# Projection and index scores of a decoder step: from two stages in turn to one stage, tile by tile

## The chip, the cores and the metric

The kernel runs on 1 core of one Trainium2 chip. TensorE (PE) multiplies, ScalarE (ACT) and VectorE (DVE) empty PSUM and work on rows, GpSimd (POOL) works on rows and issues its own DMAs, SyncE (SP) issues the other DMAs. The five engines run their own instruction streams and meet at semaphores. The metric is the device time of one execution in microseconds; lower is better.

## The reference

One layer of a decoder with 1024 prompt tokens and 8 sample tokens, width 1024. Only the parts that the change touches are shown: the projection of x, the index scores that pick keys, and the gates that use x again.

```python
z = x @ w_in
q, k, v, qi, ki, wi, u, vb, ga, gb = jnp.split(z, offsets, axis=-1)
q, k = rope_partial(q), rope_partial(k)            # 8 heads of 64 each
qi, ki = rope_partial(qi), rope_partial(ki)        # 4 index heads of 64, one index key of 64
ga, gb = sigmoid(ga + gate_bias[0]), sigmoid(gb + gate_bias[1])

# index_scores, over all visible keys (prompt: causal; sample: 2048 cached keys and its own)
dots = einsum('bthd,bsd->bths', qi, ki)
scores = einsum('bths,bth->bts', relu(dots), wi) * scale
_, idx = top_k(scores, 256)                        # then sparse attention over the chosen keys
mix = einsum('gts,bcsgd->bctgd', tril(w_spatial), layer_norm(vb))
merged = ga * (attn_out @ w_branch_a) + gb * ((u * mix) @ w_branch_b)
```

Outputs are y, k, v and ki of prompt and sample, and the sample's normalised vb rows. All work is float32.

## The kernel before

Tokens lie in 9 tiles of 128: tiles 0 to 7 are the prompt, tile 8 holds the 8 sample tokens and padding. The kernel is a row of blocks (stages). Each block ends for all engines before the next begins, and each engine works through the order written for it.

1. `project`. For each tile, 4 groups of columns (`cols`: q 512, k 512, index queries, key and weights 324, v 512) are made in PSUM banks `acc`, 8 matmuls (one per chunk k of the 1024 rows of `w_qkvi`) for each group (L160 in the first tile, where chunk after chunk arrives, L171 in the others). In the profile a float32 matmul is two MATMUL rows. ACT copies to `z` (L196 to L204), DVE rotates (L219 to L226), PE transposes `z` into three banks (L179, 11 transposes), and DVE copies these to `qT`, `kT` and `qkiT`. x comes tile by tile into three buffers. Meanwhile POOL gathers the cached index keys of the sample tokens: a loop reads a page number into a register and issues a DMA of one page (32 KB) into `kidx` (L109, L111), 128 times in two loops of 64. Nothing in this block waits for `kidx`.
2. `index_scores`. For tiles 2 to 7 and each of 4 heads, PE makes dots of depth 64 (L325), ACT takes the relu (L356), DVE weighs and adds them up in `score` (L390, L393) and caps them (L398). Then come the dots of the sample tokens with all of `kidx` (L334), with their own keys (L338), their relu (L360), and the weighing by a matmul (L344), copied by ACT to `score_s` (L365).
3. `choose_keys_and_gate`. DVE searches 7 thresholds by 31 rounds of counting (L736) and marks the chosen keys; `placed` is signalled by L785. Beside it PE makes u and v of each tile from x again (L551, weights `w_uv`), mixes (L567) and transposes (L575) them, and then makes the gates in 24 pieces (L594), for which all of x is loaded a third time, as `x_all`, into the space of `w_uv`. Before the last 6 pieces PE waits for `placed` and transposes (L607).
4. `attend` (L938 makes logits of two heads at a time, L1012 the weighted sum of the sample tokens), `merge_and_route`, `experts`, `finish`.

Of the kernel before, what the change touches and what calls it, by code (L numbers as in the profile page):

```python
# [63 lines left out]
def project(nc, ins, outs, keep):  # L64

    with nc.cleanup_on_exit(), ExitStack() as ctx:
# [6 lines left out]
        w = sb("w_qkvi", [P, KC, W_QKVI])  # L73
        x = [sb(f"xT{j}", [P, KC, P]) for j in range(BUFS)]
        z = [sb(f"z{j}", [P, ZW]) for j in range(BUFS)]
        rot = sb("rot", [P, TILES, 2, ROT_HALF])
        tmp = sb("rope_tmp", [P, 4, ROPE_HEADS, ROT_HALF])
        ident = keep["ident"]
        acc = [ctx.enter_context(nc.psum_tensor(f"acc{b}", [P, 512], F32)) for b in range(4)]
        turned = [ctx.enter_context(nc.psum_tensor(f"turned{b}", [P, 512], F32)) for b in range(3)]  # L80

        cols = [(0, AW), (AW, 2 * AW), (IDX0, W_QKVI), (2 * AW, 3 * AW)]

        x_in = [sem(f"x_in{j}") for j in range(BUFS)]
        w_in = [sem(f"w_in{k}") for k in range(KC)]
        const_in = sem("const_in")
# [5 lines left out]
        stored = [sem(f"stored{j}") for j in range(BUFS)]  # L92
        dve_step = sem("dve_step")
        table_in = sem("table_in")
        kidx_in = sem("kidx_in")

        block = ctx.enter_context(nc.Block())
        iters = TILES // BUFS

        @block.gpsimd  # L100
        def _(pool):


            pool.dma_start(keep["table"][:], ins["page_table"]).then_inc(table_in, 16)
# [8 lines left out]
            pool.wait_ge(kidx_in, 16 * N_SAMPLE * PAGES)  # L113

        @block.sync
        def _(sp):
            for k in range(KC):
                if k == 0:
                    sp.dma_start(x[0][:], ins["x_tiles"][0]).then_inc(x_in[0], 16)
                sp.dma_start(w[:, k, :], ins["w_qkvi"][k]).then_inc(w_in[k], 16)  # L120
                if k in (KC - 2, KC - 1):
                    sp.dma_start(x[k - KC + 3][:], ins["x_tiles"][k - KC + 3]).then_inc(x_in[k - KC + 3], 16)
# [4 lines left out]
            def store_and_reload(i, reload):  # L127
                for j in range(BUFS):
                    t = i * BUFS + j

                    sp.wait_ge(roped, t + 1)
                    sp.dma_start(outs["k_all"][bass.ds(t, 1)], z[j][:, AW:2 * AW]).then_inc(stored[j], 16)
                    sp.dma_start(outs["kidx_all"][bass.ds(t, 1)],
                                 z[j][:, (ROPE_HEADS - 1) * HD:ROPE_HEADS * HD]).then_inc(stored[j], 16)
                    sp.wait_ge(acc_read, t * 5 + 10)
                    sp.dma_start(outs["v_all"][bass.ds(t, 1)], keep["v"][:, bass.ds(t, 1), :]).then_inc(stored[j], 16)

                    if reload:
                        sp.wait_ge(acc_full, t * 4 + 4)
                        sp.dma_start(x[j][:], ins["x_tiles"][bass.ds(t + BUFS, 1)]).then_inc(x_in[j], 16)  # L140

            with sp.Fori(0, iters - 1) as i:
                store_and_reload(i, True)
            store_and_reload(iters - 1, False)
            for j in range(BUFS):
                sp.wait_ge(stored[j], 48 * iters)

        @block.tensor
        def _(pe):
            def tiles(i, first):  # L150
                for j in range(BUFS):
                    t = i * BUFS + j
                    pe.wait_ge(x_in[j], i * 16 + 16)
                    if first and j == 0:

                        pe.wait_ge(acc_read, 5)
                        for k in range(KC):
                            pe.wait_ge(w_in[k], 16)
                            for b, (c0, c1) in enumerate(cols):
                                mm = nc.tensor.matmul(acc[b][:, 0:c1 - c0], x[j][:, k, :], w[:, k, c0:c1],  # L160
                                                      start=(k == 0), stop=(k == KC - 1))
                                if k == KC - 1:
                                    mm.then_inc(acc_full, 1)
                        pe.wait_ge(const_in, 32)
                    for b, (c0, c1) in enumerate(cols):
                        if first and j == 0:
                            break
# [1777 lines left out]
```

## Time and profile before

| | |
|---|---|
| median of 3 runs | 1654.87 us (1654.83 to 1655.9) |
| the profiled execution | 1650.59 us, its span 1649.0 us |
| PE busy | 1448.3 us, 88% of the span |
| DVE busy | 748.8 us, 45% |
| POOL busy | 324.2 us, 20% |
| ACT busy | 296.1 us, 18% |
| mean granted clock of TensorE | 0.933 of full speed |

The span is the time between the first and the last instruction of the profiled execution; 1.6 us of its time lie outside. Busy shares are averages over stages with different limits, so that the change has to be read in the stages that it touches, which are the first three. A clock of 1.00 in a row is 2.4 GHz, 0.50 is 1.2 GHz.

### The profile page before, as it was taken

The numbers are of one execution on the slowest core, as the hardware profiler recorded it, in microseconds if no ns is written. First come the engines' busy times: TensorE is split into PE (matmuls) and PEld (weight loads), VectorE is DVE, ScalarE is ACT, GpSimd is POOL, SyncE is SP. The second block draws the span as 40 slices with busy tenths as digits, with TensorE's granted clock in tenths as the row PEclk, the third lists the DMA queues.
The fourth block names the chain that finished last, engine by engine and source line by source line (L and its number), as shares of the span: only waits on it lengthen the run. The fifth ranks groups of instructions, "written<-read, shape, count | busy, mean of one in ns | idle before, by whom it ended". The sixth has DMA issues, their size and how long they took to land. (4 is left out here: it accounts for less than half of the span.)

```text
span 1649.0 us, 17911 instructions
## 1 busy us (share of the span) xinstructions
PE 1448.3 (88%) x5557; PEld 801.4 (49%) x5557; DVE 748.8 (45%) x1669; ACT 296.1 (18%) x622; POOL 324.2 (20%) x381
## 2 busy tenths in 40 slices
PE   7999997799959999998998899997399999999800
PEld 3555454244436666665776564554244444444300
DVE  0011115498888889632659433556211111111166
ACT  0010103121221111111664100000011111111122
POOL 3333300032310001001351000111111111111139
PEclk9999997899979999998999999998599999999955
DMA  7121100310041111201331492000289899899254
GB/s 258 59 75 48 60 21 9 148 42 29 22 167 66 58 66 58 98 26 44 91 103 52 165 356 116 26 26 39 71 321 342 339 352 342 345 345 343 104 192 154
DMA packets 63101, 230.05 MB, mean 140 GB/s; under 512 B 14970, under 2 KB 28282, under 8 KB 53698
## 3 DMA queue, kind: packets, MB, share of 16 engines
q1 hardware_dynamic: 46002, 191.28, 31.4%
q0 software_dynamic: 17040, 38.00, 6.7%
q8 instruction: 35, 0.57, 0.1%
q14 instruction: 24, 0.20, 0.0%
HBM read 197.77 MB, written 39.86 MB: 144 GB/s over the span
## 5 line engine op out<-in xcount | busy, mean ns | idle before, releaser
L594 PE MATMUL ps_gate<-arena,w_gate 128*128 128x344 f32 x768 | 230.0, 457 | 6.9 <-DMA arena<-in_x_all 6.9
L1615 PE MATMUL main_ps_experts<-w_gate_up,main_e_rowsT 128*128 128x512 f32 x512 | 227.3, 597 | 1.2 <-DVE main_e_rowsT L1687 1.2
L171 PE MATMUL acc<-w_qkvi,xT 128*128 128x512 f32 (+1 forms) x512 | 201.0, 553 | 0.0
L594 PEld LDWEIGHTS ps_gate<-arena,w_gate 128*128 128x128 f32 x768 | 145.6, 191 | 85.2 <-DMA arena<-in_x_all 6.0
L736 DVE TENSOR_SCALAR_CACHE_REDUCE spare<-score,bound 128x384 bf16<-128x384 f32 (+2 forms) x198 | 174.2, 942 | 15.7 <-DVE bound L762 15.4
L1615 PEld LDWEIGHTS main_ps_experts<-w_gate_up,main_e_rowsT 128*128 128x128 f32 x512 | 95.6, 192 | 110.3 <-issue 110.3
L171 PEld LDWEIGHTS acc<-w_qkvi,xT 128*128 128x128 f32 x512 | 96.7, 190 | 98.6 <-issue 88.0
L551 PE MATMUL ps_gate<-arena 128*128 128x512 f32 x288 | 128.3, 604 | 11.0 <-DMA arena<-in_w_uv 6.7
L1334 PE MATMUL ps_merge<-w_o,mergedT 128*128 128x512 f32 x288 | 130.9, 614 | 2.9 <-DVE mergedT L1398 1.5
L1642 PE MATMUL main_ps_experts<-w_down,main_hiddenT 128*128 128x512 f32 x256 | 115.3, 593 | 0.5 <-ACT main_hiddenT L1667 0.5
L1692 DVE TENSOR_TENSOR main_hidden<-main_hidden,main_ps_experts 128x256 f32<-128x256 f32 x32 | 13.5, 421 | 220.7 <-ACT main_hidden L1662 220.7
L551 PEld LDWEIGHTS ps_gate<-arena 128*128 128x128 f32 x288 | 54.8, 193 | 79.6 <-issue 71.8
L111 POOL DMA_DIRECT2D kidx<-in_kidx_pool x128 | 66.3, 518 | 134.3 <-issue 134.3
L1334 PEld LDWEIGHTS ps_merge<-w_o,mergedT 128*128 128x128 f32 x288 | 55.8, 196 | 72.2 <-issue 67.9
L1599 POOL DMA_INDIRECT pair_out<-main_result,entries x32 | 31.9, 996 | 291.6 <-DVE main_result L1699 282.1
L219 DVE TENSOR_TENSOR rope_tmp<-z,rot 128x168 f32<-128x168 f32 x9 | 3.0, 333 | 175.4 <-ACT wi L201 175.4
L718 POOL TENSOR_TENSOR made<-made 128x344 f32<-128x344 f32 x24 | 23.7, 989 | 274.5 <-ACT made L687 274.5
L736 DVE TENSOR_SCALAR_CACHE_REDUCE spare<-score_s,bound 8x2049 bf16<-8x2049 f32 x33 | 77.0, 2334 | 0.0
L1642 PEld LDWEIGHTS main_ps_experts<-w_down,main_hiddenT 128*128 128x128 f32 x256 | 46.2, 190 | 47.1 <-issue 46.4
L1699 DVE COPY main_result<-main_ps_experts 128x512 f32<-128x512 f32 x32 | 22.1, 692 | 89.9 <-PE main_ps_experts L1642 89.9
L1325 PE MATMUL ps_merge<-attnT,w_a 128*128 128x344 f32 x192 | 58.4, 468 | 3.3 <-PEq L815 3.3
L594 PE MATMUL ps_gate<-gmT,w_gate 128*128 128x344 f32 x192 | 59.4, 452 | 0.0
(244 smaller groups left out, 1676.7 us busy)
## 6 DMA issues: line engine op xcount, KB each, us to landing
w_gate_up<-in_w_gate_up SPq DMA_DIRECT2D x32, 2048.0 KB, 8.9
w_down<-in_w_down SPq DMA_DIRECT2D x32, 1024.0 KB, 11.8
w_gate<-in_w_gate SPq DMA_DIRECT2D x8, 1280.0 KB, 6.0
f_part<-pair_out SPq DMA_DIRECT2D x16, 512.0 KB, 4.8
w_qkvi<-in_w_qkvi SPq DMA_DIRECT2D x8, 930.0 KB, 13.3
xT<-in_x_tiles SPq DMA_DIRECT2D x9, 512.0 KB, 4.3
arena<-in_x_tiles SPq DMA_DIRECT2D x9, 512.0 KB, 3.4
h_rows<-in_x_rows SPq DMA_DIRECT2D x9, 512.0 KB, 6.0
```

Source lines behind the costliest of these rows:

```text
L111: pool.dma_start(keep["kidx"][odd * HD:(odd + 1) * HD, bass.ds(n * P, P)], ins["kidx_pool"][bass.ds(page, 1)]).then_inc(kidx_in, 16)
L171: mm = nc.tensor.matmul(acc[b][:, 0:c1 - c0], x[j][:, k, :], w[:, k, c0:c1], start=(k == 0), stop=(k == KC - 1))
L551: mm = nc.tensor.matmul(ps[:, b, :], x[j][:, k, :], w_uv[:, k, b * GW:(b + 1) * GW], start=(k == 0), stop=(k == KC - 1))
L594: mm = nc.tensor.matmul(ps[:, SETS[at % 2][which], 0:n], w_gate[j][:, which * KC + k, :], right[:, k, c0:c0 + n], start=(k == 0), stop=(k ...
L718: nc.gpsimd.tensor_tensor(m[:, 1, 0:n], m[:, 1, 0:n], m[:, 2, 0:n], ALU.mult).then_inc(multiplied, 1)
L736: V.tensor_scalar(waste[0:n, at - width:at], s, column(bound, g), None, compare, ALU.add, accum_out=column(number, g)).then_inc(taken, 1)
L1325: mm = nc.tensor.matmul(ps[:, 3 + n % 3, 0:width], w_a[:, k, blk * P:(blk + 1) * P], attnT[:, k, c0:c0 + width], start=(k == 0), stop=(k = ...
L1334: mm = nc.tensor.matmul(ps[:, c, :], mergedT[:, k, t * P:(t + 1) * P], w_o[:, k, c * 512:(c + 1) * 512], start=(k == 0), stop=(k == KC - 1))
L1599: pool.indirect_dma_start(out=scratch["pair_out"].rearrange("c n d -> (c n) d"), out_offset=bass.IndirectOffsetOnAxis(ap=entries[:, r:r + ...
L1615: mm = nc.tensor.matmul(ps[:, GU, :], rowsT[j][:, k, :], w_gu[jw][:, k, :], start=(k == 0), stop=(k == KC - 1))
L1642: mm = nc.tensor.matmul(ps[:, 4 + 2 * j + c, :], hiddenT[j][:, k, :], w_dn[jw][:, k, c * 512:(c + 1) * 512], start=(k == 0), stop=(k == F ...
L1699: nc.vector.tensor_copy(result[j][:, 512:D], ps[:, 5 + 2 * j, :]).then_inc(down_dve, 1)
```

## The change

- `project` and `index_scores` become one block, `project_and_score`, written out without loops. Between the column groups of a prompt tile, PE makes transposes of the tile before and dots of a tile before (`unit_at`), two heads at a time, one from rows 0 to 63 of the array and one from rows 64 to 127.
- The sample tile comes first, beside tile 0: the 4 column groups of 32 tokens go to 4 groups of columns of the array (output rows 0, 32, 64, 96 of one bank).
- The gathered index keys lie in two buffers of 32 pages (each 2 sample tokens) and no longer in one of 128 pages. The dots of the sample tokens are made in 4 parts, at the places `dots_at`; PE waits there for the 32 gathers of the part, and POOL waits before part 2 and part 3 until the buffer has been used.
- x is loaded once and stays in `x_all` until the gates. v is no longer kept: it is stored, and loaded again in the next block.
- `w_uv` is loaded in the new block already: four chunks into the space of the gathered keys (`early`), four into that of `w_qkvi` (`front`) after the last projection. The gate weights for the first pieces are loaded at the start of the next block.

```diff
-            half_pages = N_SAMPLE // 2 * PAGES
-            for odd in range(2):
-                with pool.Fori(0, half_pages) as n:
-                    page = pool.value_load(keep["table"][0:1, bass.ds(n + odd * half_pages, 1)],
-                                           min_val=0, max_val=ins["kidx_pool"].shape[0] - 1)
-                    pool.dma_start(keep["kidx"][odd * HD:(odd + 1) * HD, bass.ds(n * P, P)],
-                                   ins["kidx_pool"][bass.ds(page, 1)]).then_inc(kidx_in, 16)
+            for i in range(PAIRS):
+                if i >= 2:
+                    pool.wait_ge(few_dots, i - 1)
+                for odd in range(2):
+                    with pool.Fori(0, PAGES) as n:
+                        page = pool.value_load(table[0:1, bass.ds(n + (odd * PAIRS + i) * PAGES, 1)],
+                                               min_val=0, max_val=ins["kidx_pool"].shape[0] - 1)
+                        pool.dma_start(kidx[i % 2][odd * HD:(odd + 1) * HD, bass.ds(n * P, P)],
+                                       ins["kidx_pool"][bass.ds(page, 1)]).then_inc(kidx_in[i % 2], 16)
...
+        unit_at = {(4, g): g for g in range(4)}
+        unit_at |= {(t, 1 + p): units.index((t - 1, p)) for t in range(5, NT) for p in range(2)}
+        dots_at = {(1, 3): 0, (2, 0): 1, (2, 2): 2, (3, 0): 3}
...
+            def few_dot(i):
+                if i == 0:
+                    pe.wait_ge(diag_ready, 4)
+                    pe.wait_ge(acc_read, AFTER_FEW + 5)
+                pe.wait_ge(kidx_in[i % 2], 16 * PIECE_PAGES * (i // 2 + 1))
+                for c in range(4):
+                    mm = nc.tensor.matmul(ps[0:BH, DOT + c, :], qi_diag[:, i * BH:(i + 1) * BH],
+                                          kidx[i % 2][:, c * 512:(c + 1) * 512], start=(i == 0), stop=(i == PAIRS - 1))
+                mm.then_inc(few_dots, 1)
...
+            first_tiles()
+            for t in range(1, NT):
+                for g in range(4):
+                    make(t, g)
+                    if (t, g) == TURN_FEW:
+                        turn_few()
+                    if g == 0:
+                        turn(t - 1)
...
+                    if (t, g) in dots_at:
+                        few_dot(dots_at[t, g])
...
+                    if (t, g) in unit_at:
+                        score_dots(unit_at[t, g])
+            turn(NT - 1)
+            for n in range(len(units) - 2, len(units)):
+                score_dots(n)
...
-            sp.wait_ge(uv_full, TILES * 2)
-            for k in range(KC):
-                sp.dma_start(x_all[:, k, :], ins["x_all"][:, k, :]).then_inc(x_all_in[k], 16)
```

POOL's program for the gather, from the program's order. A row is an instruction; L109 reads the page number, L111 is the DMA, the rest is the loop. Before, each of the two loops reads:

```order
L108 ISA
L109 TENSOR_LOAD page_table
L109 ISA x2
L111 ISA
L111 DMA kidx<-in_kidx_pool 64x128
L108 REGISTER_ALU
L108 COMPARE_AND_BRANCH
```

After, the fifth and sixth of eight loops of 16, the fifth behind POOL's first wait for PE:

```order
L149 UNCONDITIONAL_BRANCH [waits few_dots]
L149 ISA
L150 TENSOR_LOAD page_table
L150 ISA x2
L152 ISA
L152 DMA early<-in_kidx_pool 64x128
L149 REGISTER_ALU
L149 COMPARE_AND_BRANCH
```

The body of the loop has the same instructions; what is added is the wait and six more loop heads.

PE at the end of tile 2 and in tile 3 of the projection. Before (the loop over tiles; every tile reads so):

```order
L171 MATMUL acc<-w_qkvi,xT 128x512 [waits acc_read]
L171 MATMUL acc<-w_qkvi,xT 128x512 x7
L169 REGISTER_ALU
L171 MATMUL acc<-w_qkvi,xT 128x324 [waits acc_read]
L171 MATMUL acc<-w_qkvi,xT 128x324 x7
```

After (L229 projects, L247 transposes, L271 is the dots of the sample tokens with gathered keys):

```order
L271 MATMUL ps_front<-early,qi_diag 32x512 [waits kidx_in0]
L271 MATMUL ps_front<-early,qi_diag 32x512 x3
L229 MATMUL ps_front<-front,x_all 128x512 [waits acc_read]
L229 MATMUL ps_front<-front,x_all 128x512 x7
L229 MATMUL ps_front<-front,x_all 128x512 [waits acc_read,x_in3]
L229 MATMUL ps_front<-front,x_all 128x512 x7
...
L271 MATMUL ps_front<-early,qi_diag 32x512 [waits kidx_in1]
L271 MATMUL ps_front<-early,qi_diag 32x512 x3
L229 MATMUL ps_front<-front,x_all 128x512 [waits acc_read]
L229 MATMUL ps_front<-front,x_all 128x512 x7
```

The dots with gathered keys stood behind all projections (L334) and now stand inside them: part 2 before the last group of tile 2, part 3 before the second group of tile 3, each with a wait for its gathers. All of tiles 3 to 7 after that place is queued behind it.

## Rows read from the trace of the kernel before

**Rows 1.** Busy time of each engine in the first two blocks.

```profile
core 0: us, PE busy (x) PEld busy (x) DVE busy (x) ACT busy (x) POOL busy (x), PEclk, DMA share, GB/s
0.00:249.00 249.00, 238.18 (x675) 120.72 (x675) 32.36 (x90) 23.92 (x48) 67.22 (x134) 1.00 0.26 87
249.00:312.00 63.00, 51.13 (x147) 21.86 (x147) 23.55 (x38) 21.29 (x34) 0.00 (x0) 0.78 0.01 2
```

**Rows 2.** Timeline of PE, tiles 0 and 1; start and duration in us.

```profile
7.02 27.48 PE L160 MATMUL acc<-w_qkvi,xT 128*128 128x512 f32 x64 [7.02 <-DMA w_qkvi<-in_w_qkvi]
...
38.43 25.12 PE L171 MATMUL acc<-w_qkvi,xT 128*128 128x512 f32 x64
...
64.59 1.88 PE L171 MATMUL acc<-w_qkvi,xT 128*128 128x512 f32 x4
```

**Rows 3.** Timeline of POOL: gathers 1, 32, 64, 96, 128; last, landing of all 128.

```profile
8.48 0.58 POOL L111 DMA_DIRECT2D kidx<-in_kidx_pool  x1 [6.20 <-issue]
...
55.39 0.52 POOL L111 DMA_DIRECT2D kidx<-in_kidx_pool  x1 [0.99 <-issue]
...
104.01 0.52 POOL L111 DMA_DIRECT2D kidx<-in_kidx_pool  x1 [0.99 <-issue]
...
153.08 0.52 POOL L111 DMA_DIRECT2D kidx<-in_kidx_pool  x1 [1.01 <-issue]
...
202.33 0.52 POOL L111 DMA_DIRECT2D kidx<-in_kidx_pool  x1 [1.14 <-issue]
...
DMA to landing us min/median/max: 1.9/2.0/6.0
```

**Rows 4.** Timeline of PE: end of projection, index block, start of the third block.

```profile
246.54 1.36 PE L179 MATMUL turned<-ident,z 128*128 128x128 f32 x11
250.68 1.02 PE L312 MATMUL ps_index<-qkiT,ident 128*64 128x8 f32 x16 [2.78 <-PEq L66]
...
289.82 13.89 PE L334 MATMUL ps_index<-kidx,qi_diag 128*32 128x512 f32 x32 [1.21 <-ACT relu L356]
...
306.11 4.61 PE L344 MATMUL ps_index<-relu_s,wi_diag 32*8 32x512 f32 x10 [2.17 <-ACT relu_s L360]
317.26 8.73 PE L551 MATMUL ps_gate<-arena 128*128 128x512 f32 x14 [6.55 <-DMA arena<-in_w_uv]
```

**Rows 5.** Busy time in the first 19 us of prompt dots, columns as in rows 1.

```profile
255.00:274.00 19.00, 17.21 (x40) 9.42 (x36) 9.09 (x15) 6.76 (x13) 0.00 (x0) 0.50 0.00 0
```

**Rows 6.** Timeline of PE in attention: logits of two heads, 1024 and 384 keys; sample sums.

```profile
785.84 1.99 PE L938 MATMUL ps_attn<-kT,qT 64*128 64x512 f32 x8
...
872.89 0.92 PE L938 MATMUL ps_attn<-kT,qT 64*128 64x384 f32 x4
...
910.65 3.64 PE L1012 MATMUL ps_attn<-v_sel,probT_s 128*32 128x512 f32 x32
```

**Rows 7.** Timeline of ACT and DVE at the end of the index block.

```profile
287.74 1.94 ACT L356 ACTIVATE relu<-ps_index 128x1024 f32<-128x1024 f32 x2 [1.16 <-PE ps_index L325]
...
288.80 2.67 DVE L393 SCALAR_TENSOR_TENSOR score<-relu,wi,score 128x1024 f32<-128x1024 f32 x2 [0.90 <-ACT relu L356]
291.50 0.29 DVE L398 TENSOR_TENSOR score<-score,causal_cap 128x128 f32<-128x128 f32 x1
...
310.72 0.62 ACT L365 COPY score_s<-ps_index 8x512 f32<-8x512 f32 x2 [1.13 <-PE ps_index L344]
312.14 0.06 DVE L742 MEMSET bound<- 128x7 f32 x1 [20.35 <-PEq L269]
```

**Rows 8.** Third block: PE, ACT and DVE timelines, and one row of PE's waits.

```profile
471.72 1.11 PE L575 MATMUL ps_gate<-ident,u 128*128 128x128 f32 x4 [1.95 <-POOL u L709]
472.87 0.19 ACT L670 COPY gmT<-ps_gate 128x32 f32<-128x32 f32 x1 [2.08 <-PE ps_gate L575]
...
PE ps_gate L594 <- DMA arena<-in_x_all: 6.9, 5, 5.5
...
674.85 2.34 DVE L785 SCALAR_TENSOR_TENSOR score_s<-spare,score_s 8x2048 f32<-8x2048 f32 x1
...
691.50 1.15 PE L607 MATMUL ps_gate<-ident,score_s 8*128 8x8 f32 x16
```

More of the change, by code:

```diff
@@ L142, in _ @@
[L142 to L146, printed above, removed]
+            load_x(1)
+            sp.dma_start(cap[:], ins["causal_cap"]).then_inc(const_in, 16)
+            for t in range(2, NT):
+                load_x(t)
+            sp.dma_start(x_all[:, :, SEQ:], ins["x_tiles"][NT, :, :, 0:N_SAMPLE]).then_inc(rest_in, 16)
+            sp.wait_ge(roped, 1)
@@ new lines, in rectify, with read_score @@
+            def rectify(n):
+                width = (units[n][0] + 1) * P
+                for e in range(2):
+                    u = 2 * n + e
+                    act.wait_ge(dots, u + 1)
+                    if n >= 1:
+                        act.wait_ge(summed, u - 1)
+                    banks = ps[:, DOT + 2 * e:DOT + 2 * e + 2, :].rearrange("p b c -> p (b c)")
+                    nc.scalar.activation(relu[e][:, 0:width], banks[:, 0:width], ACT.Relu).then_inc(rectified, 1)
+            def read_score(c, n):
+                act.wait_ge(few_scored, n)
+                bank, width = (DOT + c, 512) if c < 4 else (DOT, 1)
+                nc.scalar.copy(score_s[:, c * 512:c * 512 + width], ps[0:N_SAMPLE, bank, 0:width]).then_inc(few_read, 1)
@@ new lines, in read_wi, with sum_heads @@
+            def read_wi():
+                dve.wait_ge(wi_turned, 1)
+                nc.vector.tensor_copy(wi_diag[:], ps[0:BH, FEW_BANK, 0:N_SAMPLE]).then_inc(diag_ready, 1)
+            def sum_heads(n):
+                t, p = units[n]
+                dve.wait_ge(acc_read, AFTER_FEW + 5 * t + 4)
+                s = score[t][:]
+                for e in range(2):
+                    u = 2 * n + e
+                    r, weight = relu[e][:, 0:(t + 1) * P], wi[:, t, 2 * p + e:2 * p + e + 1]
+                    dve.wait_ge(rectified, u + 1)
+                    if p == 0 and e == 0:
+                        last = nc.vector.tensor_scalar(s, r, weight, None, ALU.mult)
+                    else:
+                        dve.wait_ge(summed, u)
+                        last = nc.vector.scalar_tensor_tensor(s, r, weight, s, ALU.mult, ALU.add)
+                    last.then_inc(summed, 1)
+                if p == 1:
+                    dve.wait_ge(summed, 2 * n + 2)
+                    step(nc.vector.tensor_tensor(s[:, t * P:], s[:, t * P:], cap[:], ALU.min), wait=False)
@@ L252, in at @@
                 work(s - d, (j - d) % par)
-    whole = (n - deep) // par
+    whole = (n - deep) // par if loop else 0
     for s in range(deep):
@@ L591, in make_gates @@
                             for k in range(chunks):
-                                if first and at == 0 and which == 0:
-                                    pe.wait_ge(x_all_in[k], 16)
                                 mm = nc.tensor.matmul(ps[:, SETS[at % 2][which], 0:n],
@@ L1843, in build, with w_uv @@
-            choose_keys_and_gate(nc, ins, outs, keep, scratch)
+            keep["score"] = [None] * (TOPK // P) + [sb(f"score{t}", [P, (t + 1) * P], ctx=mixer)
+                                                    for t in range(TOPK // P, NT)]
+            keep["score_s"] = sb("score_s", [N_SAMPLE, PAST + 1], ctx=mixer)
+            with nc.sbuf_tensor("x_all", [P, KC, SEQ + N_SAMPLE], F32, side="right") as keep["x_all"], \
+                    nc.sbuf_tensor("front", [P, KC * W_QKVI], F32) as front:
+                keep["front"] = front
+                keep["w_uv_in"] = [whole.enter_context(nc.semaphore(f"w_uv_in{k}")) for k in range(KC)]
+                def w_uv(k):
+                    home = early if k < KC // 2 else front
+                    return home[:, k % (KC // 2) * 2 * GW:(k % (KC // 2) + 1) * 2 * GW]
+                keep["w_uv"] = w_uv
+                project_and_score(nc, ins, outs, keep)
+                choose_keys_and_gate(nc, ins, outs, keep, scratch)
```

597 lines of the change are left out of this document (321 added, 276 removed).

## The prediction

> **What bounds the kernel now.** I read the busy time by stretches first, to see which engine fills each block. In the first block PE is busy 238.2 of 249 us at full clock, and the other engines wait for it; in the second it is busy 51.1 of 63 us, at a mean clock of 0.78 [rows 1]. So PE sets the end of both, and its idle time between blocks is what a fusion can win. Then PE's timeline, for the price of a tile: 25.12 us of projection, and 26.16 us from tile to tile, transposes included [rows 2]. Then POOL's timeline, since the change puts a wait for POOL's gathers into PE's order. Gather 1 is issued at 8.48 us and gather 128 at 202.33 us: 127 steps in 193.85 us, 1.53 us each, evenly from start to end (32 gathers take 47 to 49 us), and each lands 2.0 us after its issue [rows 3]. POOL is busy 0.52 us of a step and then idle 0.99 us or a little more for no semaphore and no other engine; the step is the same while weights and x come in at the start (1.51 us over the first 31) and later, when little is loaded (1.54 us over the last 64). So the loop's own instructions set the pace, and the last page lands at 204.3 us. Before, this is free: the first reader (L334) starts at 289.82 us [rows 4], 85 us later.
>
> **The change, part by part.**
>
> *The gather now stands on PE's path.* The loop's body is the same eight instructions, so its pace is taken as it is; six more loop heads are costed at nothing (the last 64 steps hold the one loop head of before, and are 0.02 us longer in the mean). The four parts of 32 then land at 57.4, 106.0, 155.1 and 204.3 us [rows 3]. PE reaches the places of the parts as follows. Tile 0 ends after 27.48 us from 7.02 [rows 2]. The sample tile beside it is 64 MATMUL rows of 32 columns; the nearest row is the sample sum of attention, 32 such rows in 3.64 us [rows 6], where one after the other would take 13.9 as in L334 [rows 4], so four column groups do overlap and it costs 7.3 us. With some 2.5 us for ACT's copies, tile 1 starts at 44 us and part 0 is wanted at about 72 us: landed. Part 1 is wanted at about 84 us and comes at 106; part 2, two column groups on, at about 123 and comes at 155; part 3, two groups and a transpose on, at about 176 and comes at 204.3. That is some 80 us of waiting in three pieces, and nothing on PE can pass it. POOL's own new waits cost nothing: part 2 may be gathered from 76 us, and POOL comes to it at 106; part 3 from 112, and POOL comes at 155. All that PE wins in the first tiles, the shorter sample tile too, goes into these waits.
>
> *What PE still has to do after 204.3 us.* Last part of the sample dots: a quarter of 13.89, 3.5 us [rows 4]. Starting again at 1.2 GHz after 28 us idle: 2.5 us, from tile 0, 27.48 against 25.12 [rows 2], and from the start of the third block, 14 MATMUL rows in 8.73 us [rows 4], 2.7 more than the 0.43 us each at full clock (13.89 over 32). Rest of tile 3, 1348 of 1860 columns of 25.12: 18.2 us. The sample's own dots and scores: 3.9 us, between 3.5 (4 matmuls of 512 as in L334) and 4.61, the row of before, partly at low clock [rows 4]. Tiles 4 to 7: 100.5 us. Transposes of tiles 3 to 7: five times 1.04 us (26.16 less 25.12), and 0.4 each because they now share two banks and the third chunk waits until DVE has read the first; no row has that wait, so 0 to 0.8, middle taken: 7.2 us. Twelve pairs of prompt dots: attention makes the same shapes, two heads side by side, in 1.99 us for 1024 keys and 0.92 for 384 [rows 6]; mean 1.46, twelve times: 17.5 us. Before the last pair PE waits for two relus, 1.94 us [rows 7], and their signal: 2.2 us. The tail behind the last dots: two relus 1.94, the second sum 1.33, cap 0.29 [rows 7], some 0.6 of signals: 4.2 us. The block's end until PE starts again: 1.6 us, between 0.8 (ACT's last copy to DVE's first instruction, 311.34 to 312.14) [rows 7] and 2.8 [rows 4]. Sum 161.3 us, so PE starts u and v at 365.6 us. Before it is 317.26 us [rows 4]. That is 48.3 us later.
>
> *Weights early.* Before, PE starts u and v only after 6.55 us of idle, mostly for `w_uv` [rows 4]; after, four chunks lie there and four (2 MB) are asked for when the last projection ends, some 12 us ahead of use; before, 4 MB were asked for at the block's start, and PE had the first within 6.55 us and made its first 14 MATMUL rows without another wait, so 2 MB with 12 us ahead cost nothing. The saving is in the sum above already (1.6 us in place of 6.55). ACT and POOL need 11 small constants first, now without 5 MB ahead of them: hidden behind the first u and v, 14 us.
>
> *x kept.* PE waits 6.9 us in five pieces for `x_all` before and in the first gate piece; ACT's copy of the last transposes ends at 473.06, so some 0.4 us of it stays [rows 8]. Saved: 6.5 us. The first block of gate weights lies there, and the second is wanted only three pieces later. The reload of v (2 MB) has the whole of the gates to hide behind.
>
> *DVE's search beside PE.* It ends at 677.19, and PE asks for it at 691.50 [rows 8]: 14.3 us of slack. PE moves forward against DVE by 5.1 us less about 0.8 at the block's start and by 6.5 at the gates; 3.5 us of slack stay. If my terms are off and it is gone, PE waits by as much as it is ahead, one or two us.
>
> Everything behind (attention, merge, experts) is moved as a whole. Sum: +48.3 − 6.5 = +41.8 us. On the profiled execution, 1650.59 us with span 1649.0, that is 1692.4; it lies 4.3 us under the median of the runs, so on the median 1654.87 I predict 1697 us.
>
> **Rules of the skill.** Two bear on this, and the sums above stand without them. The Trainium skill, "DMA: Bandwidth & Descriptors", section "Latency and other measured facts", gives a floor of about 600 ns for a `tensor_load`, the instruction that reads the page number. With the 0.52 us of the DMA, an estimate by that page would be 1.12 us a gather, the last page at 153 us, and the kernel some 10 us faster than before. The trace has 1.53 us, and I go by it. "TensorEngine Tiling (Array Packing)", section "Key Properties", says that changing the tiling mode drains TensorE, which speaks against laying sample rows of 32 columns and pairs of 64 rows between full matmuls. The attention rows change mode at every row and contain that price; where it does not show in them (tile 0) the wait for part 1 hides it.
>
> **Rivals.** (a) *The gather does not decide* (it runs quicker than the trace of before shows, or outside a profiled execution). Then PE never waits: 7.0 + 27.5 + 7.3 + 2.5 to the end of tile 0, 175.8 for seven tiles, 11.5 for eight transposes, 13.9 + 3.9 + 17.5 + 2 for dots and scores, 8.0 for the tail: u and v at 277 us, 40 us earlier, and with the gates the whole takes 1608 us. For it: the gather was never waited for, so no row proves what it is worth on the path. Against it: its pace is even over 194 us. It turns the sign where the last gather comes 41.8 us sooner, at 1.20 us a gather instead of 1.53. 7 in 100, and 2 in 100 for a pace near 1.2 and no change. (b) *The pairs of dots do not overlap.* Then 16896 columns at 1.70 ns (13.89 us for 16 times 512) [rows 4] are 28.7 us instead of 17.5: 1708 us. Against it, the attention rows; 5 in 100. (c) *The clock stays low after the last wait*, as it did for 19 us of prompt dots before, at 17.2 us busy of 19 [rows 5]. Twenty more such us cost 10: 1707 us. For it, short dots stand between the tiles; against it, the tiles are full matmuls as in the first block, at 1.00 throughout [rows 1]. 6 in 100. (d) The forecast: 80 in 100.
>
> **How the numbers follow.** The bounds of the forecast's terms: 0.4 on scores, 2 on transposes, 2 on the restart, 2 on the block's end, and the pace of the gather; 5% of it is 10 us. So 1686 to 1706 for (d) alone. With (b), (c) and a part of the pace's doubt, 1680 to 1710 leaves out (a) and little more. A change under 0.2%, 3.3 us, can't be told from none here. Faster 0.07, same 0.02, slower 0.91.
>
> **What would show it.** In the profile after: three waits of PE at L271 for the DMA of `in_kidx_pool`, of about 22, 32 and 28 us, the last ending near 204 us; gathers still 1.53 us apart; PE's u and v from about 366 us; pairs of dots of 0.9 to 2.0 us; no idle of 5 us before the gates. I am wrong if the gathers stand closer, if PE's order does not wait there, or if the stretch from 204 us to u and v is not about 161 us.

## The result and the profile after

The kernel after the change takes 1696.4 us (1695.24 to 1698.96, 4 runs), the kernel before in the same comparison 1655.38 us (1654.83 to 1661.27, 4 runs): ratio 1.0239, 95% interval 1.0217 to 1.0262. It is slower by 2.4%. The forecast was 1697 us, range 1680 to 1710.

TensorE's waits in the changed kernel come first. The columns are tile and line, what was waited for, and then the microseconds in total, how often, and the longest.

```profile
PE ps_front L271 <- DMA early<-in_kidx_pool: 76.4, 3, 34.3
...
PE ps_gate L663 <- ACTq L737: 5.1, 1, 5.1
...
PE ps_front L298 <- ACT relu L371: 2.1, 1, 2.1
...
PE ps_front L247 <- DVE qkiT L439: 1.5, 7, 0.2
...
PE ps_gate L717 <- DVE score_s L895: 0.8, 1, 0.8
...
PE ps_gate L704 <- ACT front L780: 0.3, 1, 0.3
```

The first row is the result: 76.4 us of TensorE's time go into three waits for gathered pages, at a line that had none before, since L334 used to start 85 us behind the last page [rows 3, 4]. The last row is the other side of the change: the wait of 6.9 us for x before and in the gates [rows 8] has gone, and 0.3 us is left there.

The timeline of TensorE shows where the three waits stand and what follows them.

```profile
79.13 3.62 PE L271 MATMUL ps_front<-early,qi_diag 128*32 128x512 f32 x8
...
105.78 6.32 PE L271 MATMUL ps_front<-early,qi_diag 128*32 128x512 f32 x8 [14.32 <-DMA early<-in_kidx_pool]
112.02 11.49 PE L229 MATMUL ps_front<-front,x_all 128*128 128x512 f32 x32
157.87 5.87 PE L271 MATMUL ps_front<-early,qi_diag 128*32 128x512 f32 x8 [34.35 <-DMA early<-in_kidx_pool]
...
207.00 5.20 PE L271 MATMUL ps_front<-early,qi_diag 128*32 128x512 f32 x8 [27.70 <-DMA early<-in_kidx_pool]
212.14 7.13 PE L229 MATMUL ps_front<-front,x_all 128*128 128x512 f32 x16
...
226.82 8.83 PE L229 MATMUL ps_front<-front,x_all 128*128 128x512 f32 x16
...
359.48 1.99 PE L298 MATMUL ps_front<-qkiT 64*128 64x512 f32 x8
363.58 3.59 PE L298 MATMUL ps_front<-qkiT 64*128 64x512 f32 x8 [2.11 <-ACT relu L371]
372.31 1.22 PE L663 MATMUL ps_gate<-early,x_all 128*128 128x512 f32 x1 [5.14 <-ACTq L737]
```

Part 0 of the sample dots waits for nothing and takes 3.62 us; after a wait such a part takes 6.32, 5.87 and 5.20. The wait costs more than its own length, because TensorE starts again at a low clock. The view by stretches shows that clock (columns: stretch, length, then PE busy, PEld, DVE, ACT and POOL with their counts, granted clock, DMA share, GB/s):

```profile
105.80:112.00 6.20, 6.20 (x8) 1.22 (x8) 0.00 (x0) 0.00 (x0) 2.14 (x5) 0.56 0.08 21
112.00:123.00 11.00, 11.00 (x32) 6.00 (x32) 0.00 (x0) 0.59 (x1) 3.63 (x7) 1.00 0.08 21
...
128.00:156.00 28.00, 0.00 (x0) 0.00 (x0) 0.00 (x0) 0.00 (x0) 8.35 (x17) 0.51 0.07 20
```

In the first of these stretches, the part behind the first wait, the clock is 0.56, and in the second, the two projections behind it, 1.00. From 128 to 156 us nothing runs but POOL, 17 gathers in 28 us. The DMA engines are busy at 0.07 in that stretch, so it is not the bandwidth that TensorE waits for, nor the 2 us in which a page lands, but the issue. POOL's timeline before and behind 156 us and at the end of the gather:

```profile
149.14 0.52 POOL L152 DMA_DIRECT2D early<-in_kidx_pool  x1 [1.18 <-issue]
...
155.94 0.52 POOL L152 DMA_DIRECT2D early<-in_kidx_pool  x1 [1.18 <-issue]
157.47 0.52 POOL L152 DMA_DIRECT2D early<-in_kidx_pool  x1 [1.01 <-issue]
...
204.95 0.52 POOL L152 DMA_DIRECT2D early<-in_kidx_pool  x1 [1.13 <-issue]
```

A step is 1.53 us as before [rows 3], except from 128 to 156 us, where it is 1.70: these are pages 81 to 96, the sixth of the eight loops of 16. The last page is issued at 204.95 us and TensorE starts at 207.00.

By stages, on the profiled executions (1650.59 us before, 1696.75 after): u and v start at 372.31 us, before at 317.26, 55.05 later. The way from there to the gates is 5.5 us shorter and the gates themselves 2.4, and attention starts at 820.57 us instead of 773.46, 47.1 later. Behind it almost nothing changes (1.0 us less), as the last stretch of the two kernels shows, first before:

```profile
773.40:1649.00 875.60, 729.09 (x3114) 401.47 (x3114) 333.96 (x777) 173.46 (x356) 184.52 (x168) 0.91 0.54 200
```

and after:

```profile
820.50:1695.10 874.60, 727.23 (x3114) 400.36 (x3114) 334.12 (x777) 173.48 (x356) 184.58 (x168) 0.91 0.54 200
```

### The profile page after: what moved, and what is told of

The parts are those of the page before. It is cut to its first block and busy times, and to the rows that moved or that the text cites. A ratio compares the mean times of both kernels' runs of the same rounds, so it can differ in the third digit from the quotient of the medians.

```text
span 1695.1 us, 17588 instructions
## 1 busy us (share of the span) xinstructions
PE 1431.5 (84%) x5566; PEld 777.0 (46%) x5566; DVE 746.0 (44%) x1669; ACT 292.2 (17%) x619; POOL 326.7 (19%) x381
## 5 line engine op out<-in xcount | busy, mean ns | idle before, releaser
L229 PE MATMUL ps_front<-front,x_all 128*128 128x512 f32 (+1 forms) x448 | 184.1, 566 | 1.7 <-ACT wi L358 1.7
L846 DVE TENSOR_SCALAR_CACHE_REDUCE front<-score,bound 128x384 bf16<-128x384 f32 (+2 forms) x198 | 174.2, 942 | 19.2 <-DVE bound L872 18.9
L229 PEld LDWEIGHTS ps_front<-front,x_all 128*128 128x128 f32 x448 | 84.3, 192 | 94.1 <-issue 84.4
L704 PE MATMUL ps_gate<-x_all,w_gate 128*128 128x344 f32 x384 | 114.9, 458 | 0.3 <-ACT front L780 0.3
L704 PE MATMUL ps_gate<-x_all,front 128*128 128x344 f32 x384 | 113.2, 453 | 0.0
L152 POOL DMA_DIRECT2D early<-in_kidx_pool x128 | 66.4, 519 | 136.8 <-issue 136.8
L704 PEld LDWEIGHTS ps_gate<-x_all,w_gate 128*128 128x128 f32 x384 | 73.5, 192 | 38.7 <-issue 1.2
L704 PEld LDWEIGHTS ps_gate<-x_all,front 128*128 128x128 f32 x384 | 72.7, 190 | 37.5
L271 PE MATMUL ps_front<-early,qi_diag 128*32 128x512 f32 x32 | 21.0, 818 | 76.4 <-DMA early<-in_kidx_pool 76.4
L846 DVE TENSOR_SCALAR_CACHE_REDUCE front<-score_s,bound 8x2049 bf16<-8x2049 f32 x33 | 77.0, 2334 | 0.0
L663 PE MATMUL ps_gate<-early,x_all 128*128 128x512 f32 (+1 forms) x144 | 67.9, 616 | 9.4 <-ACTq L737 5.1
L1752 PEld LDWEIGHTS main_ps_experts<-w_down,main_hiddenT 128*128 128x128 f32 x256 | 46.2, 190 | 47.1 <-issue 46.4
```

Source lines behind the costliest of these rows:

```text
L152: pool.dma_start(kidx[i % 2][odd * HD:(odd + 1) * HD, bass.ds(n * P, P)], ins["kidx_pool"][bass.ds(page, 1)]).then_inc(kidx_in[i % 2], 16)
L229: mm = nc.tensor.matmul(ps[:, g % 2, 0:c1 - c0], x_all[:, k, t * P:(t + 1) * P], w[:, k, c0:c1], start=(k == 0), stop=(k == KC - 1))
L271: mm = nc.tensor.matmul(ps[0:BH, DOT + c, :], qi_diag[:, i * BH:(i + 1) * BH], kidx[i % 2][:, c * 512:(c + 1) * 512], start=(i == 0), stop ...
L663: mm = nc.tensor.matmul(ps[0:n, b, :], x_all[:, k, bass.ds(t * P, n)], w_uv(k)[:, b * GW:(b + 1) * GW], start=(k == 0), stop=(k == KC - 1))
L704: mm = nc.tensor.matmul(ps[:, SETS[at % 2][which], 0:n], w_gate[j][:, which * KC + k, :], right[:, k, c0:c0 + n], start=(k == 0), stop=(k ...
L846: V.tensor_scalar(waste[0:n, at - width:at], s, column(bound, g), None, compare, ALU.add, accum_out=column(number, g)).then_inc(taken, 1)
```

## The experiments

**Theory.** TensorE, in its fixed order, waits for a gather that issues one page in 1.53 us; without those waits the fusion and the kept data save time. **Rivals.** The gather only hides a second cost, which comes out when it is gone (copies, score banks, a slower pair of dots); or what costs is something else in the fused block, such as the gather and the loads disturbing each other.

### The pace of the gather: a_batch8, b_batch8, a_dose

a_batch8 is the changed kernel with eight page numbers read together, b_batch8 the kernel before with the same loop:

```diff
-with pool.Fori(0, PAGES) as n:
-    page = pool.value_load(table[0:1, bass.ds(n + (odd * PAIRS + i) * PAGES, 1)], ...)
-    pool.dma_start(kidx[i % 2][..., bass.ds(n * P, P)], ins["kidx_pool"][bass.ds(page, 1)]).then_inc(...)
+with pool.Fori(0, PAGES // 8) as n:
+    _, pages = nc.values_load_multi_w_load_instructions(table[0:1, bass.ds(n * 8 + ..., 8)], ...)
+    for m, page in enumerate(pages):
+        pool.dma_start(kidx[i % 2][..., bass.ds(n * (8 * P) + m * P, P)], ins["kidx_pool"][bass.ds(page, 1)]).then_inc(...)
```

> The changed kernel, with the page numbers read eight at a time into registers by one load ahead of eight gathers. Theory (the pace of the gather sets the time, through PE's three waits at the sample dots): the waits of 76.4 us and three restarts of about 2.2 us at the low clock go, the kernel takes about 1613 us, PE starts u and v near 289 us, gathers under 1 us apart. Rival (the interleaved order is slow by itself: PE would wait for ACT, DVE or PSUM banks there instead): over 1650 us, with new waits at the projection or transposes. Second rival (the gather's pace is set by descriptors or DMA, not by the loop's own instructions): gathers stay 1.5 us apart, the time stays near 1696 us.

> The kernel before with the same eight at a time loads of page numbers. Theory (there the gather is behind 85 us of other work): no change, 1655 us within 3 us, although the gather ends about 90 us earlier. Rival (the gather's DMAs or POOL's reads slow the projection): some us faster or slower than before.

a_dose goes the other way: each page comes by two DMAs of half a page, so that a loop step issues two.

```diff
-pool.dma_start(kidx[i % 2][..., bass.ds(n * P, P)], ins["kidx_pool"][bass.ds(page, 1)]).then_inc(...)
+for c in (0, HD):
+    pool.dma_start(kidx[i % 2][..., bass.ds(n * P + c, HD)], ins["kidx_pool"][bass.ds(page, 1), :, c:c + HD]).then_inc(...)
```

> The changed kernel with each page gathered by two DMAs of half a page: 0.52 us and one register instruction more per page. Theory: gathers of a page about 2.1 us apart, last page at about 275 us, and the whole kernel later by the same amount, about 1765 us; PE's waits grow to about 145 us. Rival (waits at the gather are only where another cost shows): less than half of the added pace reaches the end, under 1730 us.

Measured: a_batch8 1637.7 us, ratio 0.9904 (0.9876 to 0.9932); b_batch8 1658.12 us, ratio 1.0012 (0.9989 to 1.0036); a_dose 1780.1 us, ratio 1.0756 (1.0731 to 1.0782). The kernel before stands at 1655.61 us in this comparison.

In a_dose the waits are longer and there are more of them:

```profile
PE ps_front L272 <- DMA early<-in_kidx_pool: 164.5, 4, 57.3
```

TensorE has its last part at 290.90 us instead of 207.00, 83.9 later than in the changed kernel, and u and v start 81.5 us later (453.85 instead of 372.31). So the end follows the last page nearly one for one. My expectation was 15 us short (1765 us, last page at 275): the steps are 2.14 to 2.18 us, 2.3 in the fifth loop, and the last two DMAs are issued at 288.23 us. b_batch8 is the control: its last page is issued at 135.22 us instead of 202.33 [rows 3], 67 us sooner (I had expected 90), and no time comes of it. The pace is worth nothing where nothing waits for it, and 59 us in the fused kernel.

But a_batch8 is 25 us slower than I had expected. TensorE's timeline still has two waits, 20.7 us together, and the parts behind them take 4.5 us more than at full clock:

```profile
75.62 3.62 PE L273 MATMUL ps_front<-early,qi_diag 128*32 128x512 f32 x8
87.87 3.62 PE L273 MATMUL ps_front<-early,qi_diag 128*32 128x512 f32 x8
113.19 6.26 PE L273 MATMUL ps_front<-early,qi_diag 128*32 128x512 f32 x8 [10.27 <-DMA early<-in_kidx_pool]
145.46 5.49 PE L273 MATMUL ps_front<-early,qi_diag 128*32 128x512 f32 x8 [10.45 <-DMA early<-in_kidx_pool]
```

and POOL's shows why:

```profile
8.38 4.95 POOL L154 DMA_DIRECT2D early<-in_kidx_pool  x8 [6.11 <-issue]
16.26 4.95 POOL L154 DMA_DIRECT2D early<-in_kidx_pool  x8 [2.94 <-issue]
...
64.12 4.95 POOL L154 DMA_DIRECT2D early<-in_kidx_pool  x8 [2.92 <-issue]
82.91 4.95 POOL L154 DMA_DIRECT2D early<-in_kidx_pool  x8 [13.84 <-issue]
```

Eight pages take 7.9 us, about 1.0 us each. With two buffers filled at 69 us POOL stands 13.84 us: until TensorE has used part 0 (79 us), and then as long as it takes to read the next eight numbers. In the changed kernel POOL comes to this point at 105 us and finds the buffer free. With a quicker gather the two buffers are the next limit. My expectation had looked at the pace alone.

### The order of TensorE: a_late

The gather stays as it is. Only the tables of places change; eight of the twelve pairs of prompt dots go behind the last transposes.

```diff
-unit_at = {(4, g): g for g in range(4)}
-unit_at |= {(t, 1 + p): units.index((t - 1, p)) for t in range(5, NT) for p in range(2)}
-dots_at = {(1, 3): 0, (2, 0): 1, (2, 2): 2, (3, 0): 3}
-... OWN_DOT, SCORE, LAST_SCORE = ... (3, 1), (3, 2), (3, 3)
+unit_at = {(7, g): g for g in range(4)}
+dots_at = {(1, 3): 0, (2, 3): 1, (4, 2): 2, (6, 1): 3}
+... OWN_DOT, SCORE, LAST_SCORE = ... (6, 2), (6, 3), (7, 0)
```

> The changed kernel with its gather loop as it is, but the four parts of the sample dots moved to places that come after their pages have landed (before the last group of tiles 1 and 2, the last but one of tile 4, the second but last of tile 6); prompt dots then follow in tile 7 and behind it. Theory: PE's waits for the gather vanish (0 of 76.4 us), at the cost of 8 pairs of prompt dots one behind the other at the end, each with 2 us of waiting for relus and partly at the low clock, 20 to 30 us: about 1640 us. Rival (interleaving itself is slow): near 1696 us or above, since the work only changes place.

Measured: 1633.91 us, ratio 0.9877 (0.9855 to 0.99). The gathers stand where they stood (the last is issued at 205.33 us), and no row of TensorE waits for them:

```profile
158.68 3.62 PE L270 MATMUL ps_front<-early,qi_diag 128*32 128x512 f32 x8
211.26 3.62 PE L270 MATMUL ps_front<-early,qi_diag 128*32 128x512 f32 x8
...
301.54 5.09 PE L662 MATMUL ps_gate<-early,x_all 128*128 128x512 f32 x8 [5.14 <-ACTq L736]
```

The other rows of its waits show what the late places cost:

```profile
PE ps_front L297 <- ACT relu L370: 12.1, 7, 2.1
...
PE ps_front L246 <- DVE z L426: 4.5, 1, 4.5
```

Same gather, same work, 62 us less: the time of the changed kernel was lost in the order of TensorE's instructions. The gather and the loads disturbing each other can't be the cause either, since both are as they were. In the last eight pairs, one behind the other, TensorE waits 12.1 us for ACT's relus, and in the last transposes 4.5 us for DVE, so some 17 us are left to win.

### Both together: c_best, d_best

c_best is a_batch8 with places in between:

```diff
-unit_at = {(4, g): g for g in range(4)}
-unit_at |= {(t, 1 + p): units.index((t - 1, p)) for t in range(5, NT) for p in range(2)}
-dots_at = {(1, 3): 0, (2, 0): 1, (2, 2): 2, (3, 0): 3}
-... OWN_DOT, SCORE, LAST_SCORE = ... (3, 1), (3, 2), (3, 3)
+unit_at = {(5, g): g for g in range(4)}
+unit_at |= {(6, g): 4 + g for g in range(4)}
+unit_at |= {(7, 1): 8, (7, 2): 9}
+dots_at = {(1, 3): 0, (2, 0): 1, (3, 0): 2, (4, 0): 3}
+... OWN_DOT, SCORE, LAST_SCORE = ... (4, 1), (4, 2), (4, 3)
```

> The changed kernel with the page numbers read eight at a time (as a_batch8) and with the readers of the gather placed a little later: dots of part 1 at (2,0), part 2 at (3,0), part 3 at (4,0), own dot and scores at (4,1) to (4,3), the pairs of prompt dots from tile 5 on. Theory 1 (what the change costs is TensorE standing in front of a gather that is not there yet, and the fusion is worth the old idle time besides): no wait of PE for DMA at L271 or one under 3 us, u and v from about 286 us, gates started 37 us sooner than before, 1614 to 1622 us, a little less if DVE's search is the later one at L717 (its slack of before is used up; a wait of 2 to 5 us there). Theory 2 (the gather only hides another cost of the interleaving: PE loses about as much in stalls on copies and score banks once the gather is out of the way): 1635 or more, as a_late and a_batch8 gave, and idle time at L229, L247, L298 of over 15 us.

> c_best again, on another chip or at another time, beside the two others: 1613 us, ratio to the kernel before 0.975, within 2 us.

Measured: c_best 1613.27 us, ratio 0.9745 (0.9724 to 0.9766); again as d_best 1611.41 us, ratio 0.9737 (0.972 to 0.9754). This is the version that beats both kernels, by 42 us the one before and by 83 us the changed one. The waits for the gather are gone, the last page is issued at 146.41 us, and its part is used at 151.46:

```profile
90.77 3.62 PE L274 MATMUL ps_front<-early,qi_diag 128*32 128x512 f32 x8
...
121.11 3.62 PE L274 MATMUL ps_front<-early,qi_diag 128*32 128x512 f32 x8
...
151.46 3.62 PE L274 MATMUL ps_front<-early,qi_diag 128*32 128x512 f32 x8
...
278.16 1.99 PE L301 MATMUL ps_front<-qkiT 64*128 64x512 f32 x8 [2.11 <-ACT relu L374]
285.32 6.60 PE L666 MATMUL ps_gate<-early,x_all 128*128 128x512 f32 x8 [5.18 <-ACTq L740]
```

and the first block runs at full clock:

```profile
0.00:279.50 279.50, 265.04 (x829) 119.76 (x831) 51.78 (x124) 39.32 (x77) 67.10 (x134) 0.99 0.28 89
```

U and v start 87.0 us sooner than in the changed kernel: 76.4 are the waits; 6.5 the three parts that ran at a low clock (6.32, 5.87 and 5.20 against 3.62 each); 3.6 other rows at a low clock (the projections of tiles 1 to 7, 184.1 against 182.1 us busy, and the pairs, 19.0 against 17.4). That leaves 0.5 us. The rival theory, a second cost behind the gather, falls.

### The parts of the change by themselves: c_serial, d_same_rows, c_uv_late, c_x_again, d_plain

c_serial swaps two loops of `score_dots`, so that the four instructions of a pair of over 512 keys come head by head:

```diff
-for c in range(0, width, 512):
-    c1 = min(width, c + 512)
-    for e in range(2):
+for e in range(2):
+    for c in range(0, width, 512):
+        c1 = min(width, c + 512)
```

> c_best with the two heads' dots of a pair written one after the other for all columns (the head loop outside the column loop), so that two row groups no longer alternate. It computes the same. If the pairs overlap because neighbouring instructions use different halves of the array (the prediction's term of 17.5 us, its rival b of 28.7): PE's busy time in L298 rises from about 19 to about 29 us and the kernel is 8 to 11 us slower than c_best, less what the wait for DVE at L717 takes up. If the order makes no difference to the overlap: within 2 us of c_best.

Measured: 1613.23 us, ratio 0.9747 (0.9719 to 0.9774), the same as c_best, and the same time in L301 (17.5 us, 17.4 in c_best). So the swap by itself doesn't tell whether the heads overlap. d_same_rows settles it: both heads read rows 0 to 63. The second head's scores are then those of the first, and nothing else is left out.

```diff
-qki[e * HD:(e + 1) * HD, p, t * P:(t + 1) * P],
-qki[e * HD:(e + 1) * HD, 2, c:c1], start=True, stop=True)
+qki[0:HD, p, t * P:(t + 1) * P],
+qki[0:HD, 2, c:c1], start=True, stop=True)
```

> c_best with both heads' prompt dots taken from the same half of the array's rows (rows 0 to 63 for both, so the second head's scores are those of the first; nothing else is left out). c_serial has shown that the order of the four instructions of a pair makes no difference, which leaves two readings of the 1.99 us for 8 rows of 512 columns. Theory A (the two halves of the rows work at the same time, whatever the order): here both heads need the same half, and the last pair takes about 3.7 us in place of 1.99, all of L301 about 29 us in place of 18.5; the kernel is some 10 us slower than c_best. Theory B (a matmul of depth 64 costs half of one of depth 128 by itself): L301 stays at 18.5 us and the kernel is within 2 us of c_best.

Measured: 1622.83 us, ratio 0.9797 (0.978 to 0.9815), beside 0.9737 of d_best. L301 as a whole, its four widths together, first in c_best and then in d_same_rows (after the bar: busy in all, mean ns of one):

```profile
L301 PE MATMUL ps_front<-qkiT 64*128 64x512 f32 (+3 forms) x80 | 17.4, 545 | 2.1 <-ACT relu L374 2.1
```

```profile
L301 PE MATMUL ps_front<-qkiT 64*128 64x512 f32 (+3 forms) x80 | 33.2, 553 | 1.3 <-ACT relu L374 1.3
```

And its rows of 512 columns alone, in the same order:

```profile
L301 PE MATMUL ps_front<-qkiT 64*128 64x512 f32 x48 | 13.0, 632 | 2.1 <-ACT relu L374 2.1
```

```profile
L301 PE MATMUL ps_front<-qkiT 64*128 64x512 f32 x48 | 24.9, 649 | 1.3 <-ACT relu L374 1.3
```

17.4 us become 33.2, of which 1.7 are a last pair that ran partly at a low clock. In its timeline the widest pair at full clock takes 3.70 us, where c_best has 1.99:

```profile
285.12 3.70 PE L301 MATMUL ps_front<-qkiT 64*128 64x512 f32 x8
```

The mean of one row hardly differs (632 and 649 ns) while the busy time almost doubles: rows that lie on top of each other in time are counted once. The two halves of the array do work at the same time. The swap shows that two instructions for one half in a row don't hinder it, at least within four instructions.

c_uv_late asks for all of `w_uv` at the start of the third block, as the kernel before does. c_x_again loads the prompt part of `x_all` again, and TensorE waits for each chunk in the first gate piece. d_plain does both. Cores of the edits:

```diff
 # c_uv_late: gone from the first block, and in the third:
+for k in range(KC):
+    sp.dma_start(w_uv(k), ins["w_uv"][:, k, :]).then_inc(w_uv_in[k], 16)
 # c_x_again, behind the last u and v:
+for k in range(KC):
+    sp.dma_start(x_all[:, k, 0:SEQ]..., ins["x_tiles"][0:NT, :, k, :]...).then_inc(x_all_in[k], 16)
 # and in the first gate piece:
+pe.wait_ge(x_all_in[k], 16)
```

> c_best with all eight chunks of the u and v weights asked for at the start of the third block, as before the change. If the early weights are worth the old idle time less the block's end (6.55 less 1.6 us): u and v start 4 to 5 us later than in c_best and the kernel is 3 to 5 us slower. If the wait for DVE's search at L717 is what decides by then, nothing of it reaches the end: within 1 us of c_best.

> c_best with the prompt part of x_all loaded a second time in the third block, TensorE waiting for it chunk by chunk in the first gate piece, as before the change. If keeping x is worth the old idle time (6.9 us less about 0.4): the first gate piece takes 5 to 7 us longer to start or run and the kernel is 4 to 6 us slower. If DVE's search at L717 decides, the wait there shrinks by as much and the end is within 2 us of c_best.

> c_best without both keeps: all u and v weights at the start of the third block, and x_all's prompt part loaded again before the gates. It is the fusion alone, with the gather out of the way. If the two savings add up (c_uv_late 3.6 us, c_x_again 4.5 us slower than c_best by the medians): about 1621 us. If the one covers the other: about 1618. Of the change's gain, with the gather out of the way, the fusion alone would then be some 34 us and the keeps 8.

The starts, in us, are those of the last pair of dots, of u and v, of the gates and of attention in the profiled execution:

| kernel | us | ratio to before, interval | last dots | u and v | gates | attention |
|---|---|---|---|---|---|---|
| c_best | 1613.27 | 0.9745 (0.9724 to 0.9766) | 278.16 | 285.32 | 441.22 | 734.08 |
| c_uv_late | 1616.91 | 0.9774 (0.9748 to 0.9801) | 277.76 | 288.51 | 445.60 | 736.88 |
| c_x_again | 1617.77 | 0.9772 (0.9747 to 0.9796) | 275.13 | 282.30 | 436.69 | 736.78 |
| d_plain | 1625.01 | 0.9812 (0.9797 to 0.9826) | 274.93 | 285.65 | 442.76 | 743.11 |
| d_best | 1611.41 | 0.9737 (0.972 to 0.9754) | 278.27 | 285.44 | 441.53 | 734.49 |

The first waits of c_uv_late and the last of c_x_again in their timelines:

```profile
288.51 6.46 PE L660 MATMUL ps_gate<-early,x_all 128*128 128x512 f32 x8 [8.76 <-DMA early<-in_w_uv]
...
298.61 1.13 PE L660 MATMUL ps_gate<-front,x_all 128*128 128x512 f32 x2 [1.07 <-DMA front<-in_w_uv]
```

```profile
443.42 0.84 PE L713 MATMUL ps_gate<-x_all,w_gate 128*128 128x344 f32 x2 [1.98 <-DMA x_all<-in_x_tiles]
```

The intervals of c_uv_late and c_x_again overlap that of c_best, so their traces have to help, with one profiled execution each. Two executions are 3 us ahead already when the edits begin (275.13 and 274.93), which has nothing to do with them; so I count from the last dots to attention: 455.92 us in c_best and 456.22 in d_best, 459.12 in c_uv_late, 461.65 in c_x_again, 468.18 in d_plain. The kept weights are worth 3.2 us by themselves, the kept x 5.7, both together 12.0, which is more than their sum. The stretches say why. In c_uv_late TensorE comes to the gates 4.8 us late (8.76 and 1.07 of waits instead of 5.18), but gets 1.6 back behind it, 0.8 of them the wait for DVE's search, which is gone. In c_x_again the gates to attention take 300.09 us instead of 292.86, 7.2 more (waits of 4.6 in five pieces, and rows at a low clock between them), but its first u and v rows happened to run 1.5 us quicker (5.09 instead of 6.60). In d_plain neither comes back: 4.6 us to the gates and 7.4 behind them. The medians of d_plain and d_best are 13.6 us apart, near to those 12.0. The rest of the change, with the gather out of the way, is the step from 1656.02 us (before, in that comparison) to 1625.01, 31 us. That is not the interleaving alone. The pairs side by side are 11 of it (d_same_rows against d_best). The sample tile, of which the change makes four column groups at once, is some 16 more, as two rows of TensorE's timelines show, the whole tile before and one of its eight pieces after (the first takes 1.94 us):

```profile
221.57 25.12 PE L171 MATMUL acc<-w_qkvi,xT 128*128 128x512 f32 x64
```

```profile
16.75 1.06 PE L209 MATMUL ps_front<-front,x_few 128*32 128x512 f32 x8
```

So about 4 us are left for the interleaving and all else. This is an estimate: no run takes the packing of the sample tile out by itself.

## Why the prediction was right

**The gather on TensorE's path: right.** Forecast were three waits of 22, 32 and 28 us, measured 14.32, 34.35 and 27.70. The first is shorter as TensorE came to part 1 later than I had forecast (91.5 instead of 84 us). The sum, 76.4 against "some 80", did not enter the forecast of the time, which goes by the last page. a_dose, a_batch8 and a_late show this cause, from three sides.

**The last page: 2.6 us too early.** Forecast 204.3, measured 207.0 from a first gather that was 1.7 us sooner (6.80 instead of 8.48 us), so the 127 steps took 4.3 us longer than in the trace before. Some 3.3 of it are the 17 steps from 126.66 to 155.94 us. I had costed the six more loop heads at nothing; what is slow is not the heads but one loop as a whole, the sixth (pages 81 to 96). It is slow in a_late too, where TensorE works in that stretch, so it isn't TensorE's standing still. In a_dose it is the fifth loop as a whole, pages 65 to 80 (about 2.33 us a step instead of 2.17). The idle time before a DMA in these loops is the same in both, 1.2 us instead of 1.0, first a_late, then a_dose:

```profile
149.23 0.52 POOL L151 DMA_DIRECT2D early<-in_kidx_pool  x1 [1.18 <-issue]
```

```profile
163.57 1.15 POOL L153 DMA_DIRECT2D early<-in_kidx_pool  x2 [1.17 <-issue]
```

So the slow steps go with one loop of the program and not with what the other engines do; why that loop is slow is open.

**What comes after it: 165.3 us instead of 161.3.** The overlap of the pairs was forecast rightly: they take 17.4 us at full clock, against 17.5. In the changed kernel they take 19.0, since the last pair ran at a low clock (3.59 instead of 1.99 us), but the block's end with the tail was 5.14 instead of 5.8, and pairs, relus and end come out at 25.6 us against 25.5. From part 3 to the end of tile 3 it was 29.5 instead of 28.1: the restart took 1.6 us instead of 2.5, but the last projection of tile 3 ran at a low clock too (8.83 instead of 7.13 us), which I had not foreseen. The transposes took 8.4 us for five tiles instead of 7.2, with a wait for DVE of 0.21 in each. The projections of tiles 4 to 7, cut into pieces by the work between them, took 101.9 us from start to start instead of 100.5.

**Weights early and x kept: right.** 5.5 us came back on the way to the gates and 3.1 in the first 18 gate pieces, 8.6 against 6.5 forecast; 0.8 of it went into the wait for DVE. The experiments give 12.0 us for the two together, where the terms say 4.95 (6.55 less 1.6) and 6.5.

**DVE's search: the slack was taken 4.3 us too long.** I had 3.5 us left; measured is a wait of 0.8. DVE's own work from start to `score_s` became 1.3 us longer (366.4 instead of 365.05), TensorE's way from u and v to the place where it asks for the result 8.6 us shorter (365.6 instead of 374.24, forecast 6.5), and DVE starts with TensorE and not 5.1 us ahead.

**From profiled execution to median: two misses cancel.** On the profiled execution I forecast 1692.4 us and it took 1696.75. I had then added 4.3 us, because the execution shown of before lay so far under its median; that of after lies at its median. The forecast of 1697 is nearer to 1696.4 than its terms deserve.

**Rivals.** (a), the gather does not decide, is out for the changed kernel, but its sum was a fair one for the kernel that it describes: it gave u and v at 277 us and 1608 in all; with the gather out of the way c_best has 285.3 and 1613. (b) is refuted by the pairs' own time and by d_same_rows, which shows what no overlap costs: 33.2 us busy (1.7 of it from the clock), more than the 28.7 I had forecast. (c), a clock that stays low for 20 us, is not seen: after the first wait the clock is back at 1.00 from 112 us on, and all that the clock cost is the 6.5 + 3.6 us above.

**Tiling mode and page number.** What the Trainium skill, "TensorEngine Tiling (Array Packing)", section "Key Properties", says of a drain at a change of the tiling mode shows almost no price here: part 0 of the sample dots, between full matmuls, takes 3.62 us for eight rows of 512 columns on one group of 32 columns, 0.15 us more than 3.47, a quarter of 13.89 [rows 4]. The estimate of 1.12 us a gather by the floor in "DMA: Bandwidth & Descriptors" of the Trainium skill, section "Latency and other measured facts", does not hold for this loop: 1.53 us in the changed kernel too.

## What to carry to other kernels

A producer that runs free on its own engine has a price only from the day that something waits for it: before work is fused in front of such a producer, compare the place of each reader in the new order with the time of each delivery. If the readers come too early, move them first (62 us here, without touching the producer), and then quicken the producer; and look then for the next limit, here the two buffers. A wait on TensorE costs its length and a start at a low clock behind it (1.6 to 2.7 us here).

## What the runs showed of the hardware

- A loop step on POOL of one page number and one DMA takes 1.53 us, of which the DMA instruction is 0.52. With two DMAs in a step it is 2.14 to 2.18 us, of which the DMAs are 1.15, so about 1.0 us belongs to the step and not to the DMA. In one whole loop of the eight a step is about 0.17 us longer (the changed kernel, a_late, a_dose), for a reason that is open. With eight numbers read together a page takes 0.98 us, and the idle time for eight is 2.9 us, 0.37 a page.
- Float32 dots of depth 64 for two heads on the two halves of the array's rows take the same time whether the heads alternate or follow each other (1.99 us for the widest pair, four instructions), and 3.70 us if both heads use the same rows.
- After 14 to 34 us of waiting TensorE's next eight rows of 512 columns took 5.2 to 6.3 us instead of 3.62, at a granted clock of 0.56 behind the first wait; the granted clock was 0.51 in a stretch without work. Even 2.11 us of waiting for a relu was followed by a pair at 3.59 instead of 1.99 us in the changed kernel and at 3.30 in a_batch8, but not in c_best and a_dose, where the pair behind the same wait took 1.99. The order around it is the same in a_dose as in the changed kernel, so I don't know what makes the difference.
